# Values of heads 0 to 3 in the last block as seven products for eight, ahead of the heads

### Which function is being tuned?

```python
def odd_mixer(hc, hl, w_in, decay_logit, w_out, need_ctx):
    def proj(h, rope):
        u = h @ w_in
        q, k, v, g = jnp.split(u, 4, axis=-1)
        ...
        if rope:
            q, k = axial_rope(q), axial_rope(k)
        return q, k, v, g
    qc, kc, vc, gc = proj(hc, False)
    ql, kl, vl, gl = proj(hl, True)
    lg = jax.nn.log_sigmoid(decay_logit.astype(jnp.float32))
    ...
    rc_f, oc_f = retention_scan(qc, kc, vc, lg[0], zeros, False)
    _, ol_f = retention_scan(ql, kl, vl, lg[0], rc_f, False)
    rc_b, oc_b = retention_scan(flip(qc), flip(kc), flip(vc), lg[1], zeros, True)
    _, ol_b = retention_scan(flip(ql), flip(kl), flip(vl), lg[1], rc_b, True)
    ...
    o = of + flip(ob)
    o = o * lax.rsqrt(jnp.mean(o * o, axis=-1, keepdims=True) + EPS)
    return (o.reshape(...) * jax.nn.silu(g)) @ w_out
```

### What does the change do?

Units 0 to 11 (slabs 12 and 13, heads 0 to 3) become three folds, 11 to 13, one for each tile t and t + 3, ahead of the heads. Here the slabs take the place of the weight halves: product j multiplies the tokens (or the sums of tokens already made for the keys) with one or two whole slabs' halves, and four sums of the slabs are made once, two in the last step of the gates and two after it, in the memory of the left sums. Both slabs are marked as used after the third fold. The units left over, 12 to 23, are done two to a head (places 0 and 2) in heads 0 to 5.

```diff
@@ -3296,9 +3296,9 @@
     v.tensor_tensor(x, x, rot, ALU.add).then_inc(*k.says(DVE, *what, "turned", j))
 
 
-FOLDS = [("q", 1), ("q", 2), ("q", 3), ("k", 0), ("k", 1), ("k", 2), ("k", 3), ("g", 0), ("g", 1), ("g", 2), ("g", 3)]
+FOLDS = [("q", 1), ("q", 2), ("q", 3), ("k", 0), ("k", 1), ("k", 2), ("k", 3), ("g", 0), ("g", 1), ("g", 2), ("g", 3)] + [("v", t) for t in range(3)]
 FOLD_FIRST = {"q": -1, "k": 3, "g": 7}
-FOLD_PART = {"q": (0, HALF, TC), "k": (4, 3 * P, 0), "g": (8, HALF, TC)}
+FOLD_PART = {"q": (0, HALF, TC), "k": (4, 3 * P, 0), "g": (8, HALF, TC), "v": (12, 2 * P, 0)}
 FOLD_ORDER = (1, 2, 6, 5, 3, 7, 4)
 
 
@@ -3382,6 +3382,15 @@
     k.mark(PE, "slab used", k.slab("od_in", fold_slab(m)))
 
 
+def fold_out(k, m, h, s):
+
+    what, n = FOLDS[m]
+    if what == "v":
+        return k.V[:, 3 * s + n, h * 2 * P:(h + 1) * 2 * P]
+    w = FOLD_PART[what][1]
+    return {"q": k.Q, "k": k.Kr, "g": k.Gr}[what][:, 2 * n + h, s * w:(s + 1) * w]
+
+
 def fold_kept_act(k, m):
 
     a, w = k.nc.scalar, FOLD_PART[FOLDS[m][0]][1]
@@ -3394,11 +3403,11 @@
 def fold_base_dve(k, m):
 
     what, s = FOLDS[m]
-    v, w, O = k.nc.vector, FOLD_PART[what][1], {"q": k.Q, "k": k.Kr, "g": k.Gr}[what]
+    v, w = k.nc.vector, FOLD_PART[what][1]
     p1, x0, x1, x2 = (k.FP[:, j, 0:w] for j in range(4))
     v.wait_ge(*k.when("fold kept", m))
     v.wait_ge(*k.when("fold", m, 2))
-    v.tensor_tensor(O[:, 2 * s, 0:w], p1, fold_ps(k, m, 2), ALU.add).then_inc(*k.says(DVE, "fold low", m))
+    v.tensor_tensor(fold_out(k, m, 0, 0), p1, fold_ps(k, m, 2), ALU.add).then_inc(*k.says(DVE, "fold low", m))
     v.wait_ge(*k.when("fold", m, 6))
     settled(k, v.tensor_tensor(x0, p1, fold_ps(k, m, 6), ALU.add), "fold base", m)
     v.wait_ge(*k.when("fold", m, 5))
@@ -3408,19 +3417,75 @@
 def fold_ends_dve(k, m):
 
     what, s = FOLDS[m]
-    v, w, O = k.nc.vector, FOLD_PART[what][1], {"q": k.Q, "k": k.Kr, "g": k.Gr}[what]
+    v, w = k.nc.vector, FOLD_PART[what][1]
     p1, x0, x1, x2 = (k.FP[:, j, 0:w] for j in range(4))
     v.wait_ge(*k.when("fold", m, 3))
     v.wait_ge(*k.now(DVE))
-    v.tensor_tensor(O[:, 2 * s, w:2 * w], x1, fold_ps(k, m, 3), ALU.add).then_inc(*k.says(DVE, "fold high", m))
+    v.tensor_tensor(fold_out(k, m, 0, 1), x1, fold_ps(k, m, 3), ALU.add).then_inc(*k.says(DVE, "fold high", m))
     v.wait_ge(*k.when("fold", m, 7))
     settled(k, v.tensor_tensor(x2, x0, fold_ps(k, m, 7), ALU.add))
-    v.tensor_tensor(O[:, 2 * s + 1, w:2 * w], x2, fold_ps(k, m, 5), ALU.add).then_inc(*k.says(DVE, "fold end", m))
+    v.tensor_tensor(fold_out(k, m, 1, 1), x2, fold_ps(k, m, 5), ALU.add).then_inc(*k.says(DVE, "fold end", m))
     v.wait_ge(*k.when("fold", m, 4))
-    v.tensor_tensor(O[:, 2 * s + 1, 0:w], x2, fold_ps(k, m, 4), ALU.add).then_inc(*k.says(DVE, "folded", m))
-    if what != "g":
+    v.tensor_tensor(fold_out(k, m, 1, 0), x2, fold_ps(k, m, 4), ALU.add).then_inc(*k.says(DVE, "folded", m))
+    if what in "qk":
         for n in range(2):
             k.mark(DVE, "od", what, "kept", 2 * s + n)
+
+
+def value_fold_left(k):
+
+    w = [k.slab_view("od_in", 12 + h, DT, 2 * P) for h in range(2)]
+    return {(h, e): w[h][:, e:DT:2, :] for h in range(2) for e in range(2)}, [k.VL[:, (j + 2) % 4] for j in range(4)]
+
+
+def value_fold_first_dve(k):
+
+    v, (A, S) = k.nc.vector, value_fold_left(k)
+    for h in range(2):
+        v.wait_ge(*k.when("slab", k.slab("od_in", 12 + h)))
+    v.wait_ge(*k.when("fold", 9, 3))
+    settled(k, v.tensor_tensor(S[0], A[1, 0], A[1, 1], ALU.add))
+    v.tensor_tensor(S[1], S[0], A[0, 0], ALU.subtract).then_inc(*k.says(DVE, "value fold left", 6))
+
+
+def value_fold_last_dve(k):
+
+    v, (A, S) = k.nc.vector, value_fold_left(k)
+    v.wait_ge(*k.when("fold", 10, 3))
+    v.wait_ge(*k.when("value fold left", 6))
+    v.tensor_tensor(S[3], A[0, 1], S[1], ALU.subtract).then_inc(*k.says(DVE, "value fold left", 3))
+    v.tensor_tensor(S[2], A[0, 0], A[1, 0], ALU.subtract).then_inc(*k.says(DVE, "value fold left", 7))
+
+
+def value_fold_pe(k, t):
+
+    pe, m, (A, S) = k.nc.tensor, 11 + t, value_fold_left(k)
+    B, R = fold_right(k, "k")
+
+    def times(j, left, right):
+        for i in range(4):
+            mm = pe.matmul(fold_ps(k, m, j), right[:, i, t * P:(t + 1) * P], left[:, i, :], start=(i == 0), stop=(i == 3))
+        mm.then_inc(*k.says(PE, "fold", m, j))
+    for h in range(2):
+        pe.wait_ge(*k.when("slab", k.slab("od_in", 12 + h)))
+    pe.wait_ge(*k.when("fold kept", m - 1))
+    times(1, A[0, 0], B[0, 0])
+    pe.wait_ge(*k.when("fold low", m - 1))
+    times(2, A[0, 1], B[1, 0])
+    pe.wait_ge(*k.when("value fold left", 6))
+    pe.wait_ge(*k.when("fold base", m - 1))
+    times(6, S[1], R[:, 1])
+    pe.wait_ge(*k.when("fold end", m - 1))
+    times(5, S[0], R[:, 0])
+    pe.wait_ge(*k.when("value fold left", 3))
+    times(3, S[3], B[1, 1])
+    pe.wait_ge(*k.when("value fold left", 7))
+    times(7, S[2], R[:, 2])
+    pe.wait_ge(*k.when("folded", m - 1))
+    times(4, A[1, 1], R[:, 3])
+    if t == 2:
+        for h in range(2):
+            k.mark(PE, "slab used", k.slab("od_in", 12 + h))
 
 
 def odd_queries_pe(k):
@@ -3527,12 +3592,15 @@
     for s in range(4):
         if s < 3:
             fold_left_dve(k, 8 + s)
+        else:
+            value_fold_first_dve(k)
         axial_dve(k, ("od", "k"), k.Kr, TC, 2 * s)
         fold_base_dve(k, 7 + s)
         if s == 0:
             decay_tables_dve(k)
         axial_dve(k, ("od", "k"), k.Kr, TC, 2 * s + 1)
         fold_ends_dve(k, 7 + s)
+    value_fold_last_dve(k)
 
 
 def value_unit_pe(k, u):
@@ -3541,12 +3609,10 @@
     g = k.slab("od_in", 12 + s)
     wv = k.slab_view("od_in", 12 + s, DT, 2 * P)
     pe.wait_ge(*k.when("slab", g))
-    if u >= 2:
+    if u >= 2 * NC + 2:
         pe.wait_ge(*k.when("value kept", u - 2))
-    else:
-        pe.wait_ge(*k.when("folded", 10))
     for kk in range(DT):
-        mm = pe.matmul(k.ps[:, 3 + 4 * (u % 2), 0:256], k.H[:, kk, t * P:(t + 1) * P], wv[:, kk, :], start=(kk == 0), stop=(kk == DT - 1))
+        mm = pe.matmul(k.ps[:, 7 - 4 * (u % 2), 0:256], k.H[:, kk, t * P:(t + 1) * P], wv[:, kk, :], start=(kk == 0), stop=(kk == DT - 1))
     mm.then_inc(*k.says(PE, "value unit", u))
     if t == NC - 1:
         k.mark(PE, "slab used", g)
@@ -3556,7 +3622,7 @@
 
     a, s, t = k.nc.scalar, u // NC, u % NC
     a.wait_ge(*k.when("value unit", u))
-    a.copy(k.V[:, t, s * 256:(s + 1) * 256], k.ps[:, 3 + 4 * (u % 2), 0:256]).then_inc(*k.says(ACTE, "value kept", u))
+    a.copy(k.V[:, t, s * 256:(s + 1) * 256], k.ps[:, 7 - 4 * (u % 2), 0:256]).then_inc(*k.says(ACTE, "value kept", u))
 
 
 def c2(k, name, a=0, n=None):
@@ -3634,6 +3700,8 @@
     if h >= 2:
         pe.wait_ge(*k.when("retention out kept", h - 2))
         pe.wait_ge(*k.when("retention sum read", h - 2))
+    else:
+        pe.wait_ge(*k.when("fold base" if h == 0 else "folded", 13))
     pe.wait_ge(*k.when("od", "k", "turned", RH - 1))
     for c in range(NC):
         mm = pe.transpose(k.ps[:, b.bank + c // 4, (c % 4) * P:(c % 4 + 1) * P], k.Kr[:, h, c * P:(c + 1) * P], k.c("ident"))
@@ -3667,7 +3735,7 @@
 
     pe, b = k.nc.tensor, k.heads[h % 2]
     pe.wait_ge(*k.when("keys decayed", h))
-    pe.wait_ge(*k.when("value kept", NC * (h // 2) + NC - 1))
+    pe.wait_ge(*(k.when("value kept", NC * (h // 2) + NC - 1) if h >= 4 else k.when("folded", 13)))
     for d, order in enumerate((FORWARD, BACKWARD)):
         for j, c in enumerate(order):
             i = max(j - 1, 0)
@@ -3751,8 +3819,8 @@
 def fill_pe(k, h, i):
 
     pe = k.nc.tensor
-    if NC + 3 * h + i < 4 * NC:
-        value_unit_pe(k, NC + 3 * h + i)
+    if i != 1 and h < NC:
+        value_unit_pe(k, 2 * NC + 2 * h + i // 2)
         return
     for n, kk in EARLY_PRODUCTS.get((h, i), ()):
         pe.wait_ge(*k.when("slab", k.slab("od_out", 0)))
@@ -3763,14 +3831,14 @@
 
 def fill_act(k, h, i):
 
-    if NC + 3 * h + i < 4 * NC:
-        value_unit_act(k, NC + 3 * h + i)
+    if i != 1 and h < NC:
+        value_unit_act(k, 2 * NC + 2 * h + i // 2)
 
 
 def retention_pe(k):
 
-    for u in range(NC):
-        value_unit_pe(k, u)
+    for t in range(3):
+        value_fold_pe(k, t)
     for h in range(RH):
         retention_scores_pe(k, h)
         if h:
@@ -3786,6 +3854,9 @@
 
 def retention_dve(k):
 
+    for t in range(3):
+        fold_base_dve(k, 11 + t)
+        fold_ends_dve(k, 11 + t)
     for h in range(RH):
         retention_scores_dve(k, h)
         if h:
@@ -3799,8 +3870,8 @@
 def retention_act(k):
 
     log_exp_act(k)
-    for u in range(NC):
-        value_unit_act(k, u)
+    for t in range(3):
+        fold_kept_act(k, 11 + t)
     for h in range(RH):
         if h:
             retention_square_act(k, h - 1)
@@ -3951,6 +4022,7 @@
     k.Kr, values = k.at("Kr", [P, RH, TA]), k.top
     k.V = k.at("V", [P, NC, D])
```

(1 more changed line is left out.)

### What does the profiler show before the change?

One profiled execution on the slowest core, in us unless ns is written; L12 is line 12 of the kernel. 1 busy time (PEld: TensorE's weight loads), 2 busy tenths in 40 slices (PEclk: granted clock), 3 DMA queues, 4 the chain that ended last, 5 costly groups with the idle time before them and its releaser, 6 DMA issues.

```text
span 2438.8 us, 40049 instructions
## 1 busy us (share of the span) xinstructions
PE 2294.6 (94%) x17170; PEld 1710.4 (70%) x17170; DVE 1731.1 (71%) x2924; ACT 641.6 (26%) x1321; POOL 236.2 (10%) x261
## 2 busy tenths in 40 slices
PE   7989989999997999999999989999897998999997
PEld 3676558888883788888756576675765754668973
DVE  3886477887798889878847969789797116774443
ACT  1314241111003311111043344444543312111111
POOL 2000000201541002024400000000000000000000
PEclk9999999999999999999999999999999898999998
DMA  8232335555432233343222101000010032112102
GB/s 336 88 120 88 129 112 173 173 172 171 162 126 77 88 130 130 130 147 133 94 89 83 37 23 36 12 30 22 19 36 20 2 119 76 67 65 70 35 18 103
DMA packets 42368, 227.93 MB, mean 93 GB/s; under 512 B 4752, under 2 KB 4880, under 8 KB 26064
## 3 DMA queue, kind: packets, MB, share of 16 engines
q1 hardware_dynamic: 21600, 140.56, 16.1%
q0 software_dynamic: 20016, 82.72, 10.0%
q10 hardware_dynamic: 576, 2.11, 0.2%
HBM read 219.07 MB, written 6.29 MB: 92 GB/s over the span
## 4 chain that ended last, share of the span: by engine, by line
PE 83%; DVE 12%; ACT 2%; issue 2%; DMA 1%; POOL 0%; ACTq 0%; DVEq 0%; POOLq 0%
PE ps L689 21%; PE ps L2302 10%; PE ps L911 7%; PE ps L3359 5%; PE ps L3549 3%; PE ps L2078 3%; PE ps L1045 2%; PE ps L461 2%; PE ps L1730 2%; PE ps L3744 2%; PE ps L2312 2%; PE ps L2321 2%; PE ps L1086 1%; PE ps L2990 1%; PE ps L3022 1%
## 5 line engine op out<-in xcount | busy, mean ns | idle before, releaser
L2302 PE MATMUL ps<-H,ring 128*128 128x256 f32 (+1 forms) x832 | 271.4, 487 | 5.4 <-ACT LW L2521 2.6
L689 PE MATMUL ps<-right_sums,left_sums 128*128 128x256 f32 x1056 | 242.8, 379 | 2.7 <-DVE left_sums L669 2.7
L2302 PEld LDWEIGHTS ps<-H,ring 128*128 128x128 f32 x832 | 157.4, 190 | 112.8 <-issue 92.8
L689 PEld LDWEIGHTS ps<-right_sums,left_sums 128*128 128x128 f32 x1056 | 200.5, 190 | 30.6 <-DVE left_sums L669 3.5
L689 PE MATMUL ps<-H,ring 128*128 128x256 f32 x704 | 164.2, 385 | 11.4 <-ACT H L632 11.4
L911 PE MATMUL ps<-G,ring 128*128 128x256 f32 x704 | 159.8, 379 | 0.0
L689 PEld LDWEIGHTS ps<-H,ring 128*128 128x128 f32 x704 | 134.6, 192 | 34.2 <-issue 11.5
L911 PEld LDWEIGHTS ps<-G,ring 128*128 128x128 f32 x704 | 133.8, 190 | 18.1
L381 POOL DMA_DIRECT2D ada_late<-ada_rest x104 | 55.9, 538 | 684.5 <-DVE mod L361 372.1
L756 ACT ACTIVATE C<-U,params_sb 128x512 f32<-128x512 f32 x44 | 35.8, 814 | 315.7 <-DVE U L781 315.7
L689 PE MATMUL ps<-H,left_sums 128*128 128x256 f32 x352 | 86.9, 388 | 0.0
(11 more groups left out here) (628 smaller groups left out, 4971.3 us busy)
## 6 DMA issues: line engine op xcount, KB each, us to landing
ada_late<-ada_rest POOLq DMA_DIRECT2D x104, 512.0 KB, 3.8
ring<-w_up SPq DMA_DIRECT2D x44, 1024.0 KB, 4.8
ring<-w_down SPq DMA_DIRECT2D x16, 1024.0 KB, 4.9
ring<-od_in SPq DMA_DIRECT2D x16, 1024.0 KB, 4.9
ring<-ev_in SPq DMA_DIRECT2D x15, 1024.0 KB, 4.8
ada_early<-ada_rest POOLq DMA_DIRECT2D x24, 512.0 KB, 4.8
ada_first_sb<-ada_first SPq DMA_DIRECT2D x7, 1024.0 KB, 16.4
ring<-ab_in SPq DMA_DIRECT2D x7, 1024.0 KB, 6.1
```

Of the source, the lines that this page charges most:

```text
L689: return pe.matmul(product(k, n, j), lhsT[:, i, :], rhs[:, i, :], start=(i == 0), stop=(i == 3))
L2302: mm = pe.matmul(k.ps[:, bank + b, 0:tn], wv[:, kk, (i % 2) * P:(i % 2 + 1) * P], k.H[:, kk, t0:t0 + tn], start=(kk == 0), stop=(kk == DT ...
```

### How fast was the old version?

| | us |
|---|---|
| median of 3 runs (lowest, highest) | 2440.76 (2439.26, 2443.21) |
| profiled execution: time, span | 2440.05, 2438.8 |
| busy in the span: TensorE, VectorE, ScalarE | 2294.6 (94%), 1731.1 (71%), 641.6 (26%) |
| L3549, value units, 384 instructions on TensorE | 85.9 |
| fold 10, the last of the gates, ends on TensorE at | 2220.3 |
| first transposes of head 0 at | 2241.87 |

### What happened to the run time?

New time over old: 1.0036, so close to no change.

| | before | after |
|---|---|---|
| median (lowest, highest), us | 2441.36 (2439.26, 2444.31) | 2449.98 (2447.85, 2452.30) |
| ratio after / before | | 1.0036, 95% interval 1.0023 to 1.0049 |
| profiled execution's span, us | 2438.8 | 2448.1 |
| busy TensorE / VectorE, us | 2294.6 / 1731.1 | 2292.5 / 1746.9 |
| last gate fold ends on TensorE, us | 2220.33 | 2218.04 |

(Six executions of each.) The kernel became slower, by 8.6 us in the medians; the interval is 5.6 to 12 us. In the profiled executions the difference from the last gate fold on is 11.6 us. Ahead of that point the new execution was 2.3 us earlier, in work that the change leaves as it was (the four kernels of the experiments, which share that work, reached it between 1.1 and 2.5 us later than the kernel before), so the spans differ by only 9.3 us.

The account below looks back on a forecast made before the run. TensorE was taken to bound the stage. Work -5.2, slab 13 +4.9, VectorE +4 and +1.5, slab 14 +3, slow products +2 sum to +10.2 us: 2451 us, range 2446.5 to 2455.

Parts of the forecast that it names:

- Work: a gain of 5.2 us, the heads' saving whole: Ahead of the heads 21 half-unit products replace 21.0 us by 36.7 (+15.7); the heads lose six units (-20.9); sum -5.2 us.
- Wait for slab 13: 4.9 us: At the first value product, which waits for both slabs; slab 13's load is issued when the last gate fold ends: +4.9 us.
- VectorE, held in program order by the same slab, stops TensorE for 4 us and then for 1.5 us more: First value fold: sums, rotation and addition before the second product idle TensorE about 4 us; later products are held another 1.5.
- Slow products after gaps: 2 us in all: Products on TensorE after the forecast gaps run slower than usual, as seen after an earlier 2.45 us gap: +2 us.
- Head 0's wait for slab 14: some 3 us: Head 0's first unit waits for its slab, since slabs 14 and 15 can be asked for only after the third fold: +3 us.
- The strongest rival, waits mostly hidden and 2436 us: Loads land sooner or VectorE catches up, so the work's saving stands: 2436 us; chance 0.07 for faster by over 0.2%.

### Why the kernel became slower, and what the prediction had right and wrong

**The main cause.** The three value folds (seven products for eight) need both weight slabs, 12 and 13, at once and keep both until the third fold ends, and the weight ring has two slots. So slab 13 can be asked for only when the last gate fold releases slab 11, and slab 14 only when the last value fold releases slab 12: of two loads of some 5 us that had run beside the matmuls, 4.91 and 3.54 us now run while TensorE stands. The changed kernel took 2450.0 us against 2441.4 (ratio 1.0023 to 1.0049). With the wait for slab 13 taken out (both halves of the folds read from slab 12) it took 2442.5 us, no different from the kernel before, which took 2443.0 in that series (ratio 0.9988 to 1.0005); with the wait of head 0 for slab 14 taken out as well it took 2435.3 us, 0.28% faster than before (ratio 0.9961 to 0.9982).

The Trainium skill's page Trainium Kernel Development and Optimization, section Best Practices, advises two buffers so that transfers overlap with compute. The trace agrees from the other side: the ring still has two slots, but both are in use by one step, and in the 5 us of the first gap TensorE is busy for 0.09 us while 210 GB/s are loaded.

**The forecast of slower, 2451 us.** It came true: 2450.0 us, inside the forecast range of 2446.5 to 2455. The mechanism was the forecast one; several of its terms were mis-sized and made up for each other. That the time came within about 1 us of the forecast is therefore in part luck.

- *Work: a gain of 5.2 us, the heads' saving whole.* Right. Without the folds' waits three folds took 36.3 us, where 36.7 was forecast. A head fell from 17.68 to 14.23 us, and twelve plain units put ahead, two in a head, left the time as it was (2442.7 us, ratio 0.9991 to 1.0009). Without the waits for both slabs the folds gave 6.2 us from the last gate fold to the end of the span; 0.75 us of that is the gap that the value units had had behind the last gate fold, where the folds follow at once.
- *Wait for slab 13: 4.9 us.* Measured 4.91 us.
- *VectorE, held in program order by the same slab, stops TensorE for 4 us and then for 1.5 us more.* Mis-sized: 2.31 us and nothing. VectorE's work up to the addition that frees the second product took 5.7 us (2222.94 to 2228.64), as forecast. But the forecast took a product to last its usual time and added slow products as a term of their own, and the two overlap: the first product ran slowly, 3.44 us, into what would have been idle time. At the usual 1.73 us a product (12.09 / 7), the second and third, begun at 2228.70, would have been done at 2232.16, and the fourth waits for an addition that ended at 2233.63: by this estimate 1.5 us of idle time, as forecast, which their slowness filled. Idle time and slow products of that fold together, 2.31 + 3.5 us, are close to the 5.5 us forecast for VectorE alone. With VectorE's two sums put last the 2.31 us gap went, and the kernel took 2452.2 us, no better (ratio to before 1.0026 to 1.0050).
- *Slow products after gaps: 2 us in all.* Mis-sized: 6.7 us, of which 3.5 in the first value fold, 1.8 in head 0's first unit, and 1.4 in the last head, which the forecast did not name.
- *Head 0's wait for slab 14: some 3 us.* Measured 3.54 us.

With the measured terms: -6.2 (work, with the 0.75 us gap) + 4.91 + 2.31 + 3.5 + 3.54 + 1.8 + 1.4 = 11.3 us, against 11.6 us between the traces from the last gate fold to the end. The forecast sum was 10.2 us; the medians differ by 8.6.

**The slow products.** After the 4.91 us gap the granted clock was 0.50, the lower of TensorE's two clocks, 1.2 GHz, from 2223 to 2225; it was back at 1.00, 2.4 GHz, from 2226 to 2229, and after the 2.31 us gap it was 0.50 again from 2230 to 2232. After the wait at head 0 it was 0.50 from 2271 to 2272. Products took up to 1.8 times their usual time. In the kernel with VectorE's sums put last, which has no second gap, the clock was 0.50 all the way from 2227 to 2233, and two products took 6.67 us that take 3.62 at 2.4 GHz. The Trainium skill's page TensorE: Matmul & The Clock Gate, Part 1, describes these two clocks, the lower after idleness and the higher after sustained work; these traces agree: in the changed kernel the lower followed each of the three gaps, and the higher came back while products ran. A wait of TensorE therefore cost more than its length here: the gaps of 4.91, 2.31 and 3.54 us, 10.8 us in all, came with 5.3 us of slower products behind them.

**The strongest rival, waits mostly hidden and 2436 us,** would have needed the loads to come earlier. With the waits taken out the kernel did take 2435.3 us, 7.8 us less than the kernel before in the same series, so the rival's time was about that of the work alone. In the changed kernel only some 1.5 us of the second load, which took 5.01 us, lay beside matmuls of head 0, and nothing of the first.

### What carries over to other kernels?

Before a product is re-formed over two weight blocks at once, count the slots of the buffer: a step that holds all of them stops the loads behind it, and the loads at its start and its end stand bare. Saved matmuls are to be set against those loads, and against the slower products that follow a stop. Look in the stretches for the pair "TensorE idle, DMA busy" when a gap names no releaser, and take out one load's wait at a time to price it.

### What did the runs show of the hardware that was not expected?

The same gap of 2.50 us, ahead of the last head's output, cost nothing more before and 1.4 us in the changed kernel. The timeline of the kernel before and of the changed one:

```profile
2372.04 0.49 PE L3698 MATMUL ps<-ATT_1r,V 128*128 128x128 f32 x2 [2.50 <-DVE Rst L3687]
2372.37 0.39 PE L3699 MATMUL ps<-XA,Rst 128*128 128x128 f32 x2
```

```profile
2379.96 0.79 PE L3766 MATMUL ps<-ATT_1r,V 128*128 128x128 f32 x2 [2.50 <-DVE Rst L3755]
2380.55 0.63 PE L3767 MATMUL ps<-XA,Rst 128*128 128x128 f32 x2
```

The pairs took 0.63 us instead of 0.39 after a gap of the same length; the granted clock was 0.51 from 2380 to 2383 in the changed kernel and 1.00 from 2372 to 2375 before. In the chain the last head's states and what follows them up to the next product took 7.69 us before and 9.09 after; among the experiments the kernel without the waits for slabs and the one with plain units took 7.68, the other two, with both halves from slab 12 and with VectorE's sums put last, 9.3. The three slow executions are those of the three kernels in which head 0 waits for slab 14, some 110 us earlier; with one profiled execution of each kernel, that the one leads to the other is not shown. A gap of this length thus cost 1.4 to 1.6 us in some executions and nothing in others, which is as much as some changes are worth.
